# Forget, query-scaling and query-copy operations moved behind the gate tiles of a two-layer decoder step on eight cores

**Trace summary.** How to read it: one execution, slowest core, us unless ns; L and a number is a source line. 1 busy time by engine, 2 the same in 40 slices (tenths; PEclk the granted TensorE clock), 3 DMA queues, 4 the chain that set the end, 5 groups by cost and what they waited for, 6 DMA issues and landing times.

```text
span 1054.7 us, 16219 instructions; the slowest of 8 cores (1044.5 to 1054.7 us)
## 1 busy us (share of the span) xinstructions
PE 1008.4 (96%) x7258; PEld 954.4 (90%) x7258; DVE 572.3 (54%) x801; ACT 204.2 (19%) x259; POOL 313.9 (30%) x178
## 2 busy tenths in 40 slices
PE   6999999999999999999999999986999999999987
PEld 6999999999999999999999998976999898884556
DVE  6798335473336583336694338679466520015675
ACT  7211111011111001111002115243000020003542
POOL 1312122112122113122213125464444514423211
PEclk9999999999999999999999999998999999999999
DMA  8112021011121111021012022084277714548010
GB/s 255 43 46 61 31 80 41 30 50 51 30 80 41 31 50 51 30 79 42 30 37 64 31 58 67 19 259 141 81 238 242 240 62 157 184 159 249 32 41 21
DMA packets 29023, 93.29 MB, mean 88 GB/s; under 512 B 3413, under 2 KB 5749, under 8 KB 28794
## 3 DMA queue, kind: packets, MB, share of 16 engines
q1 hardware_dynamic: 19482, 58.40, 17.7%
q0 software_dynamic: 9328, 33.84, 10.0%
q10 hardware_dynamic: 144, 0.02, 0.0%
HBM read 90.04 MB, written 2.20 MB: 87 GB/s over the span
## 4 chain that ended last, share of the span: by engine, by line
PE 86%; DVE 10%; DMA 1%; issue 1%; ACT 1%; SPq 0%; DVEq 0%
PE ps L823 64%; PE ps L923 3%; PE ps L924 3%; PE ps L925 3%; PE ps L838 2%; PE ps L878 2%; PE ps L1098 2%; PE ps L1010 2%; PE ps L987 2%; DMA w_raw<-in_weights 1%; DVE pp_nm L1673 1%; PE ps L1141 1%; PE ps L1106 1%; DVE hl L1265 1%; DVE x L1379 1%
## 5 line engine op out<-in xcount | busy, mean ns | idle before, releaser
L567 POOL TENSOR_TENSOR w_lo<-w_raw,w_hi 128x1024 fp32r<-128x1024 f32 (+2 forms) x98 | 225.4, 2309 | 581.7 <-ACT w_hi L655 581.5
L823 PE MATMUL ps<-hl,w_hi 128*128 128x344 f32 (+1 forms) x1824 | 341.0, 322 | 0.8 <-DVE u_sb L1329 0.7
L823 PEld LDWEIGHTS ps<-hl,w_hi 128*128 128x128 f32 x1824 | 296.1, 189 | 12.0 <-issue 12.0
L823 PE MATMUL ps<-hl,w_lo 128*128 128x344 f32 x912 | 193.6, 320 | 0.0
L655 ACT CAST w_hi<-w_raw 128x1024 fp32r<-128x1024 f32 (+2 forms) x105 | 101.5, 973 | 447.3 <-DMA w_raw<-in_weights 446.8
L823 PEld LDWEIGHTS ps<-hl,w_lo 128*128 128x128 f32 x912 | 153.1, 188 | 0.0
L1379 DVE TENSOR_TENSOR x<-x,ps 128x1032 f32<-128x1032 f32 x64 | 78.6, 1228 | 67.2 <-PE ps L823 66.6
L823 PE MATMUL ps<-y_hi,w_hi 128*128 128x344 f32 (+1 forms) x384 | 81.7, 321 | 3.3 <-DVE x L1379 1.8
L823 PE MATMUL ps<-y_lo,w_hi 128*128 128x344 f32 (+1 forms) x384 | 81.1, 320 | 0.0
L823 PE MATMUL ps<-y_hi,w_lo 128*128 128x344 f32 (+1 forms) x384 | 81.0, 319 | 0.0
L923 PE MATMUL ps<-w_hi,hl 128*128 128x256 f32 (+1 forms) x240 | 69.3, 289 | 7.6 <-DVE z_t L1572 7.2
(11 more groups left out here) (236 smaller groups left out, 1407.4 us busy)
## 6 DMA issues: line engine op xcount, KB each, us to landing
w_raw<-in_weights SPq DMA_DIRECT2D x86, 512.0 KB, 6.8
x<-in_x_t SPq DMA_DIRECT2D x8, 516.0 KB, 12.4
w_raw<-in_weights SPq DMA_DIRECT2D x16, 256.0 KB
s_sb<-decay SPq DMA_DIRECT2D x1, 1024.0 KB, 8.9
w_raw<-in_weights SPq DMA_DIRECT2D x2, 408.0 KB
out_k<-k_all SPq DMA_DIRECT2D x1, 528.0 KB, 19.1
out_y<-out_g SPq DMA_DIRECT2D x2, 264.0 KB, 2.4
k_raw<-in_cache_k,k_idx POOLq DMA_INDIRECT x32
```

Source lines behind the costliest of these rows:

```text
L567: nc.gpsimd.tensor_tensor(w_lo[s][:, 0:width], w_raw[s][:, 0:width], w_hi[s][:, 0:width].bitcast(F32), ALU.subtract).then_inc(pool_wl, 1)
L823: mm = nc.tensor.matmul(out, w, a[b], start=first and i == 0, stop=last and i == 2)
```

**Old kernel.**

- median of 3 runs: 1057.24 us (1056.87 to 1059.18)
- the profiled execution: 1056.46 us
- its span (core 4, the slowest): 1054.7 us
- spans of all cores: 1044.5 to 1054.7 us
- TensorE busy: 1008.4 us, 96%
- VectorE, ScalarE, GpSimd busy: 572.3, 204.2, 313.9 us

**Computes.**

```python
x = x + pool_mixer(rms_norm(x))     # layer 0: u, z = h @ w_in; windowed means of u; mix; * silu(z); @ w_out
x = x + fox(rms_norm(x))            # layer 1
y = rms_norm(x)                     # final
# fox: forgetting attention
q, k, v, z, f = split(h @ w_in)             # 1024 columns each, f: 16 heads
logf = log_sigmoid(f + b_f)                 # also an output
c = cumsum(logf)                            # over positions
s = q.k / 8 + c[query] - c[key]             # causal; samples see cached keys too
y = (softmax(s) @ v * silu(z)) @ w_out
```

**Modification.** VectorE: `forget_ratio`, the scaling of q, `mask_rows` and `forget_rows` are all done after the last gate tile, in this order; `sample_queries` follows `sample_decay_rows`, ahead of the first `key_turn`. A copy of r_own is put into bank 7, and the gate multiplications read it there. Of the low halves of the normed x, number 3 is made after the last addition. ScalarE: the Ln follows the cast of ("v", 2, 1) and the last gate's Silu. GpSimd: the first four gathers of key rows are issued before the two memsets. SP: the copy of logf stands behind the load of ("v", 2, 1). TensorE: in ("o", 3, 2) the products with the high half of the second row start on a semaphore of their own.

```diff
@@ -414,8 +414,8 @@
         act_h, act_sq, dve_sq, pool_sq, dve_h, dve_v, act_r, dve_r = (
             sem(n) for n in ("act_h", "act_sq", "dve_sq", "pool_sq", "dve_h", "dve_v", "act_r", "dve_r"))
 
-        dve_cst, dve_po, act_z, dve_y, dve_c, dve_pool = (
-            sem(n) for n in ("dve_cst", "dve_po", "act_z", "dve_y", "dve_c", "dve_pool"))
+        dve_cst, dve_po, act_z, dve_yh, dve_y, dve_c, dve_pool = (
+            sem(n) for n in ("dve_cst", "dve_po", "act_z", "dve_yh", "dve_y", "dve_c", "dve_pool"))
 
         dve_tot, pe_tri, dve_dec, dve_ix = (sem(n) for n in ("dve_tot", "pe_tri", "dve_dec", "dve_ix"))
 
@@ -531,7 +531,7 @@
                     sp.dma_start(pool_out, pool_o[:, :, :]).then_inc(st_pool, 16)
                     sp.dma_start(lsel[:, :, :].rearrange("p h r -> p (h r)"), consts[:, C_LS:C_SEL]).then_inc(ld_ls, 16)
                     sp.dma_start(sel[:, :], consts[0:NH, C_SEL:C_TM]).then_inc(ld_sel, 16)
-                if CH[n] == ("v", 1, 0):
+                if CH[n] == ("v", 2, 1):
                     sp.wait_ge(dve_lf, 3)
                     sp.dma_start(logf_out, lf[0][:, :, :]).then_inc(st_lf, 16)
                 if CH[n] == ("q", 0, 3):
@@ -605,6 +605,10 @@
             for n in range(N_MIX + 3, CH_AT["v", 2, 0]):
                 low(n)
 
+            pool.wait_ge(dve_ix, 1)
+            wait_done(pool, ("g", 0, KT - 1))
+            key_rows(0)
+
             pool.wait_ge(st_lf, 16)
             wait_done(pool, ("ft",))
             nc.gpsimd.memset(ckq[0:64, :].bitcast(F32), 0.0).then_inc(pool_ck, 1)
@@ -612,10 +616,7 @@
             pool.wait_ge(pool_ck, 1)
             nc.gpsimd.memset(ckq[64:P, :].bitcast(F32), 1.0).then_inc(pool_ck, 1)
             pool.wait_ge(pool_ck, 2)
-            pool.wait_ge(dve_ix, 1)
-
-            wait_done(pool, ("g", 0, KT - 1))
-            for u in range(QUADS):
+            for u in range(1, QUADS):
                 for c in lows.get(u, ()):
                     low(CH_AT[c])
                 key_rows(u)
@@ -715,7 +716,7 @@
                 if c == ("q", 0, 1):
                     act.wait_ge(dve_lf, 1)
                     nc.scalar.activation(lf[1][:, :, :], lf[1][:, :, :], ACT.Exp, scale=-1.0).then_inc(act_lf, 1)
-                if c == ("q", 0, 5):
+                if c == ("g", 0, KT - 1):
                     act.wait_ge(dve_lf, 2)
                     nc.scalar.activation(lf[2][:, :, :], lf[2][:, :, :], ACT.Ln).then_inc(act_lf, 1)
 
@@ -1060,11 +1061,22 @@
                 elif c == ("o", NG - 1, 2):
 
                     halves = [tile_start(c + (j,)) for j in range(2)]
-                    for k in range(2):
-                        pe.wait_ge(dve_y, 4 * g + 3 + k)
+                    pe.wait_ge(dve_y, 4 * g + 3)
+                    for j, half in enumerate(halves):
+                        row_step(half, n, y_hi, y_lo, 2, 0, P * j, 512)
+                    w, s = (w_hi, w_lo), SLOT[n]
+                    pe.wait_ge(dve_yh, 4 * g + 4)
+                    for low in range(2):
+                        if low:
+                            pe.wait_ge(dve_y, 4 * g + 4)
                         for j, half in enumerate(halves):
-                            mm = row_step(half, n, y_hi, y_lo, 2, k, P * j, 512)
-                            if k == 1:
+                            at = slice(512 + P * j, 512 + P * j + P)
+                            for part in w[:2 - low]:
+                                for b, (first, width) in enumerate(BLOCKS):
+                                    mm = nc.tensor.matmul(half_ps(half)[:, b, 0:width], part[s][:, at],
+                                                          (y_lo if low else y_hi)[:, 1, first:first + width],
+                                                          start=False, stop=low == 1)
+                            if low:
                                 mm.then_inc(tile_done[half], 1)
                     for j in range(2, 4):
                         row_tile(c + (j,), n, y_hi, y_lo, 2, at=P * j, step=512)
@@ -1369,7 +1381,8 @@
                 if (g, d) == (0, 0):
                     page_decay()
                     dve.wait_ge(st_dec, 32)
-                link(V.tensor_copy(y_hi[:, d % 2, :], t1[:, 0:T]))
+                V.tensor_copy(y_hi[:, d % 2, :], t1[:, 0:T]).then_inc(dve_yh, 1)
+                dve.wait_ge(dve_yh, 4 * g + d + 1)
                 V.tensor_tensor(y_lo[:, d % 2, :], t1[:, 0:T], y_hi[:, d % 2, :].bitcast(F32), ALU.subtract).then_inc(dve_y, 1)
 
             def add_out(c, j):
@@ -1444,9 +1457,9 @@
                         add_out(c, j)
                         if c == ("o", NG - 1, 2) and j >= 2:
                             norm_low(1, j - 2)
-                        if c == ("o", NG - 1, 3) and j < 2:
-                            norm_low(1, 2 + j)
-            for k in range(4, KT):
+                        if c == ("o", NG - 1, 3) and j == 0:
+                            norm_low(1, 2)
+            for k in range(3, KT):
                 norm_low(1, k)
 
 
@@ -1539,10 +1552,11 @@
             dve.wait_ge(ld_bf, 16)
             link(V.memset(lf[0][:, TT, :], 0.0))
             dve.wait_ge(dve_own, 1)
-            r_own = r_bc[:, SEQ - P:SEQ + NQ]
+            r_own, r_ps = r_bc[:, SEQ - P:SEQ + NQ], b7[:, 0:OWN]
 
             value_out(0, 0)
             norm_row(1, ("v", 0, "t", 1))
+            link(V.tensor_copy(r_ps, r_own))
             value_out(0, 1)
             low(CH_AT["q", 0, 2])
             value_out(0, 2)
@@ -1556,26 +1570,20 @@
                 dve.wait_ge(dve_q, f + 1)
                 freed(V.tensor_tensor(q_t[:, f, :], q_t[:, f, :], src[:, OWN:2 * OWN], ALU.add), key)
                 low(CH_AT[key] + 3)
-                if f == 3:
-                    forget_ratio()
-            taken(("q", 0, KT - 1))
-            taken(("q", 0, KT - 2))
-            link(V.scalar_tensor_tensor(q_t[:, :, :], q_t[:, :, :], QSCALE, r_own.unsqueeze(1).to_broadcast([P, KT, OWN]),
-                                        ALU.mult, ALU.mult))
-            dve.sem_inc(dve_qs, 1)
             for f in range(KT):
                 key = ("g", 0, f)
                 wait_done(dve, key)
                 src = ps[:, own_bank(key), 0:2 * OWN]
                 link(V.tensor_copy(z_t[:, f, :], src[:, 0:OWN]))
                 link(V.tensor_tensor(z_t[:, f, :], z_t[:, f, :], src[:, OWN:2 * OWN], ALU.add))
-                freed(V.tensor_tensor(z_t[:, f, :], z_t[:, f, :], r_own, ALU.mult), key)
+                freed(V.tensor_tensor(z_t[:, f, :], z_t[:, f, :], r_ps, ALU.mult), key)
                 low(CH_AT[key] + 3)
-                if f == 0:
-                    forget_rows()
-                if f == 4:
-                    sample_queries()
+            forget_ratio()
+            link(V.scalar_tensor_tensor(q_t[:, :, :], q_t[:, :, :], QSCALE, r_own.unsqueeze(1).to_broadcast([P, KT, OWN]),
+                                        ALU.mult, ALU.mult))
+            dve.sem_inc(dve_qs, 1)
             mask_rows()
+            forget_rows()
 
             def sample_decay_rows():
                 dve.wait_ge(pe_cr, 1)
@@ -1611,6 +1619,7 @@
             forget_queries()
 
             sample_decay_rows()
+            sample_queries()
             key_turn(0)
             value_out(1, 1)
             for u in range(QUADS - 1):
```

**Outcome.** The edit saved 0.8% of the run time.

The changed kernel has a median of 1049.4 us over its five runs, 1047.7 over the four in which no die was slowed, against 1057.2 before; the ratio is 0.992, with an interval of 0.9893 to 0.9947. The profiled execution took 1045.58 us. Now die 0 ends last, with core 1 at 1043.8 us; core 4, the slowest before, ends at 1039.0.

What follows compares the result with a forecast made beforehand. TensorE, busy 96% of the span, was taken as the bound, so only its idle or slow-clock time could be won. Core 4: 0.4 + 12.6 - 3.3 = 9.7 us off, giving 1046.8, plus 0.8 for the median: 1047.5, range 1041.5 to 1054.5.

Steps and rivals of the forecast that it cites:

- signs named for being wrong: Ln over 16 us after the last gate tile, clock falling at either new wait, or gaps over 5 us between gate tiles.
- Step 1: Tail of the pool layer: norm low 3 moved gains 0.4 us (0 to 0.9); high half first gives 0.
- Step 2: Row factor in a bank: gate multiplications 0.3 us each; core 4's saving of some 1.6 us VectorE time is hidden.
- Step 3: Own q and gate tiles: both long stalls and half clock go, gaps of 2 us (0 to 5.4) stay, 33.4 in all.
- Step 4: Late forget chain: row transposes 45.7 us after first own matmul, gaining 12.6 on core 4, with a 2.6 us TensorE wait.
- Step 5: Between row transposes and first scores: late logf, GpSimd races and query copies make TensorE wait 3.3 us (0 to 5.5).
- lower branch: Ahead of the first scores, if both races with GpSimd are won: TensorE waits about 2.4 us.
- rival A: All waits hidden: chunks land in 5 us and logf early, so 1042 us; chance 0.15.
- rival C: No gain or slower: Ln's chunk lands some 12 us after the last gate tile, clock falls; 1055 or 1060; chance 0.13.
- Step 6: Earlier first key gathers: 0 directly; their 2 MB beside the Ln's chunk are counted in its 7.1 us landing.
- B: Ring of weights bounds the gates, not VectorE's time: gaps of 5.4 us or more, 1053 us; chance 0.17.
- D: The change does nothing; excluded for the gates as far as VectorE is named for both stalls; no chance given.

**Why the prediction was right, step by step.**

The direction and the size were right: 1047.5 was predicted, against the 1047.7 above. But the steps missed in both directions, and the sum of 9.7 us (10.9 on the spans) came out as well as it did because the misses cancel in part; that is luck. One of the signs named for being wrong did appear: the clock fell at the wait ahead of the first scores.

- **Step 1, wrong in sign.** +0.4 was predicted and 0.9 was lost. I asked only whether the low half was in time, not when each tile ends. The new order lets both tiles end together, and the wait behind them is for an addition. Moving norm low 3 gives nothing: with the old order the stage takes 27.6, exactly as before, and TensorE's waits for additions there come to the same 0.9 us in all (core 1).
- **Step 2, right alone, wrong in company.** "Hidden once the stalls are gone" fails: without the bank some 2 us open ahead of the first value tile, and half clock behind them costs 1.5 more on seven cores. It is in the other kernel, before, that it is hidden, behind the query copies. Gate multiplications in a bank all take 0.29 or 0.30, as predicted.
  The Trainium skill (SBUF — State Buffer, "SBUF: two separate sides") says that GpSimd and a VectorE instruction that has two SBUF inputs, or runs in a two-port mode, lock each other out of the ports they share, and that whichever starts first keeps them for its whole instruction. The 3.30 us beside GpSimd's low halves, of an operation with two SBUF inputs, against 1.21 without, agrees. The cast (2.31 against 0.21) has one input, and no row here shows its mode.
- **Step 3, right.** Both stalls are gone, with the half clock between and behind the own tiles; 33.4 us were predicted for the own tiles and the cores took 31.5 to 33.5. The forget chain accounts for the first stall; the second took the query copies and the contended multiplication together (7.2, then 2.7 without the copies).
- **Step 4, the term mis-sized.** The landing was taken at 7.1 us and is 4.6 (3.7 to 5.5 on the eight cores), so the forget rows are ready 9.6 us after the last gate tile (735.33 - 725.7) and not 12.3, just as the first value tile ends. The wait of 2.6 at the transposes doesn't come: 42.7 us instead of 45.7, a gain of 15.6 instead of 12.6. Here rival A was right. The 7.1 came from a stretch in which eight weight loads and a transfer of 1 MB shared the queue; the load of this very chunk, in the kernel before, core 0, at 729.1, had taken:

```profile
DMA to landing us min/median/max: 4.3/4.3/4.3
```

- **Step 5, right in place and size, short by its tail.** 3.3 us predicted, 3.1 seen, from the causes named: logf landing, two races lost, 18 copies at 0.18. Its lower branch was wrong: by its own sum, 23.3 less 4.8 for both races won is 18.5, and that is no wait, not 2.4; the run with the low halves first has a wait of 0.3. What the sum lacks is the half clock behind the wait, which only rival C had. The 64 score matmuls take 3.36 us on core 1, where the clock is 0.50, and 1.96 at full clock, for a later unit on core 4:

```profile
822.20 1.96 PE L988 MATMUL ps<-kt,q_bd 128*32 128x128 f32 x64
```

The second unit follows after mostly 12.1 us where it was mostly 11.5: its gathers are late too (754.69), but on core 1 TensorE doesn't wait for them; they set the pace only when the first scores come earlier, as in the run with the low halves first. That between the scores nothing seems lost (-0.2 above) is the slow late step, which happened to be 1.35 us shorter on core 1 than on core 4 before.
- **Step 6, right.** 0, by the experiment with the gather put back.
- **Rivals.** B is out: gaps of 0.9 us in all are left at low halves of GpSimd between the own tiles of core 1. C is half there: its landing of 12 us didn't come, but the clock did fall, after only 3.1 us of waiting, where the prediction had wanted 5.5. D is out.

**What to carry to other kernels.**

When small operations are moved out of one engine's busy stretch, look for the place where that engine already waits, and put them there: behind the wait the query copies cost nearly their full time (2.7 of 3.0 us), ahead of it about half. They are free only as far as they fit into the wait. An operation shortened in front of others that wait for the same engine saves nothing until those are gone; test such parts both alone and by taking them out of the whole. Before reordering products of two tiles, ask when each tile ends and who needs its bank.

**What the runs showed that I had not expected.**

A wait of 2.4 or 3.1 us was followed by a stretch at half clock (0.52 and 0.50); I had reckoned with that only from the stalls of 5.4 us. It isn't the length of the wait alone that decides: in the changed kernel six of eight cores fell to half clock around the new wait, core 3 with 2.3 us and core 7 with 3.2 didn't. After the 5.8 us of the doubled copies it reaches further, 0.50 and then 0.64 over six microseconds.

On one die, in every kernel profiled, the last step between the scores of cached keys takes 16 to 21 us instead of 13.4 on the other die. Core 1 (first row) and core 4 (second) of the changed kernel, at the same place:

```profile
825.00:830.00 5.00, 3.23 (x31) 1.88 (x24) 0.06 (x1) 0.00 (x0) 2.81 (x3) 1.00 0.98 249
```

```profile
825.00:830.00 5.00, 5.00 (x33) 5.00 (x33) 4.82 (x5) 0.00 (x0) 1.88 (x2) 1.00 0.95 299
```

At full clock, with nothing that the profile names in front of it, TensorE of core 1 is busy for 3.2 of the 5 us. In the profile of the kernel before it is the die of cores 4 to 7, in all later ones, those of small edits to the kernel before among them, the die of cores 0 to 3; so it isn't the change's. It largely decides which core ends last. Its cause stays open; no experiment here touched it.
